# Attention of the second block run beside its projections, and the second layer's memory keys and values made later

### What does this kernel compute?

```python
# layer 1 (retention), layer 2 (dilated): each also has a memory branch
mem_n = rmsnorm(mem, mem_norm_g)
k_mem, v_mem = mem_n @ w_mem_kv[layer]          # 2 x 1024 columns
x = x + concat([o_layer * silu(gate), o_mem * silu(gate_m)]) @ w_out
...
# second block
h, hc = modulate(rmsnorm(x)), modulate(rmsnorm(ctx))
q_da, k_da, v_da, c_q, c_kv, k_rope = split(h @ w_in)     # and of hc
q_mla, kv_mla = rmsnorm(c_q) @ w_uq, rmsnorm(c_kv) @ w_ukv
o_da = softmax(q1 k1) v - lam * softmax(q2 k2) v          # over 256 context + 256 own keys
o_mla = softmax(q_mla k_mla) v_mla
x = x + g1 * (concat([rmsnorm(o_da) * subln_w * 0.8, o_mla]) @ w_o)
h2 = modulate(rmsnorm(x))
x = x + g2 * ((silu(conv(h2 @ w_up_g)) * (h2 @ w_up_u)) @ w_down)
out = rmsnorm(x)
```

### What does the change do?

The linears are put in another order. `mem_b` moves from the start to behind `out_a`: the transposed, split memory rows (`mhi`, `mlo`) are stored to DRAM early and loaded back, and the norm of layer 2's input (`x_norm_b`) becomes a side line beside `mem_b`. `gates_b` is split in two around `mem_q_b`. In the second block `x_q` and `x_kv` are cut into halves by heads, `out_2` into `out_l` (latent heads) and `out_d` (differential heads). The attention is one side line beside `x_k0` to `out_l`: four latent lines abreast, each with a bank of its own, then the two differential lines abreast in the same four banks, one step per unit. GpSimd multiplies the partial output of `out_l` by `g1` and adds the residual; VectorE adds that of `out_d`. The gain `subln_w` goes into the split of the transposed rows. Waits for the end of a linear are taken out of the engines' programs and put where the freed memory is first written (`room_after`). The core of the diff:

```diff
     jobs = [
-        ("mem_b", t["w_mem_kv"][1], KD, blocks_of(0, 2 * MEMW)),
         ("mem_a", t["w_mem_kv"][0], KD, blocks_of(0, 2 * MEMW)),
         ("qkv_a", t["w_in_a"][0], KD, blocks_of(0, 4096)),
         ("gates_a", t["w_in_a"][0], KD, blocks_of(6144, 1024) + blocks_of(7168, 1024) + blocks_of(4096, 2048)),
         ("out_a", t["w_out_a"][0], KM, blocks_of(0, D)),
+        ("mem_b", t["w_mem_kv"][1], KD, blocks_of(0, 2 * MEMW)),
+        ("gates_m", t["w_in_b"][0], KD, blocks_of(4 * D + MEMW, MEMW)),
         ("mem_q_b", t["w_in_b"][0], KD, blocks_of(4 * D, MEMW)),
-        ("gates_b", t["w_in_b"][0], KD, blocks_of(4 * D + MEMW, MEMW) + blocks_of(3 * D, MEMW)),
+        ("gates_d", t["w_in_b"][0], KD, blocks_of(3 * D, MEMW)),
     ]
     for h in range(0, DH, 2):
         jobs += [(f"q_b{h}", t["w_in_b"][0], KD, pair_q(h)), (f"kv_b{h}", t["w_kv"], KD, pair_kv(h))]
@@ -182,13 +183,18 @@
         ("out_b", t["w_out_b"][0], KM, blocks_of(0, D)),
         ("ctx_tail", t["w_in_2"][0], KD, [[(3456, 320)]]),
         ("ctx_kv", t["w_in_2"][0], KD, blocks_of(1024, 2048)),
+        ("x_tail", t["w_in_2"][0], KD, [[(3072, 512)], [(3584, 192)]]),
         ("ctx_ukv", t["w_ukv_2"][0], KR // P, ukv),
-        ("x_tail", t["w_in_2"][0], KD, [[(3072, 512)], [(3584, 192)]]),
-        ("x_q", t["w_in_2"][0], KD, blocks_of(0, 1024)),
+        ("x_q0", t["w_in_2"][0], KD, blocks_of(0, BLK)),
         ("x_uq", t["w_uq_2"][0], QR // P, uq),
         ("x_ukv", t["w_ukv_2"][0], KR // P, ukv),
-        ("x_kv", t["w_in_2"][0], KD, blocks_of(1024, 2048)),
-        ("out_2", t["w_o_2"][0], KD, blocks_of(0, D)),
+        ("x_k0", t["w_in_2"][0], KD, blocks_of(1024, BLK)),
+        ("x_v0", t["w_in_2"][0], KD, blocks_of(2048, BLK)),
+        ("x_q1", t["w_in_2"][0], KD, blocks_of(BLK, BLK)),
+        ("x_k1", t["w_in_2"][0], KD, blocks_of(1024 + BLK, BLK)),
+        ("x_v1", t["w_in_2"][0], KD, blocks_of(2048 + BLK, BLK)),
+        ("out_l", t["w_o_2"][0][AH * P:], LH, blocks_of(0, D)),
+        ("out_d", t["w_o_2"][0][:AH * P], AH, blocks_of(0, D)),
         ("up", t["w_up_2"][0], KD, [[(f * BLK + h * FF, BLK)] for f in range(FF // BLK) for h in range(2)]),
         ("down", t["w_down_2"][0], KF, blocks_of(0, D)),
...
-        room_after = {("mix_b", 0): f"kv_b{DH - 2}", ("mix_b", 4): "late_b"}
-
-        LATE = {name: 1 for name in ("cq", "ck", "da", "h2", "out")}
+        room_after = {("mix_b", 0): f"kv_b{DH - 2}", ("mix_b", 4): "late_b", ("mix_a", 0): "gates_a", ("hb", 0): "out_a",
+                      ("hx", 0): "out_b", ("h2", 0): "out_d", ("mix_d", 0): "x_v1"}
+
+        LATE = {name: 1 for name in ("cq", "ck", "lat", "da", "h2", "out")}
 
         def pairs_of(name):
...
-        def pe_latent():
-            for h in range(LH):
+        def pe_latent(i):
+            bank, tt = mla_bank[i], i % 2
+            q = slice(tt * P, (tt + 1) * P)
+            yield from pe.wait_ge(hi, ("kr_x", 0))
+            yield from pe.wait_ge(lo, ("cq", 1))
+            yield from pe.wait_ge(lo, ("ck", 0))
+            yield from pe.wait_ge(ada_d, ("sum", ADA_BLOCKS - 1))
+            yield from pauses(i % 3)
+            for h in range(i // 2, LH, 2):
                 half = slice((h % 2) * ROPE, (h % 2 + 1) * ROPE)
                 yield from pe.wait_ge(taken_a, ("x_uq", h // 2))
                 for job in ("ctx_ukv", "x_ukv"):
-                    yield from pe.wait_ge(taken_a, (job, 3))
-                    yield from pe.wait_ge(taken_d, (job, 3))
-                yield from pe.wait_ge(hi, ("kr_x", 0))
-                for tt in range(NT):
-                    q = slice(tt * P, (tt + 1) * P)
-                    if (h, tt) != (0, 0):
-                        yield from pe.wait_ge(mla_d, (h, 0, "out") if tt else (h - 1, 1, "out"))
-                    else:
-                        yield from pe.wait_ge(lo, ("ck", 0))
-                    nc.tensor.matmul(psS[:, 0, :], qnT[:, h, q], knT[:, h, :], start=True, stop=False)
-                    nc.tensor.matmul(psS[:, 0, :], qrT[half, h // 2, q], krT[half, :], start=False, stop=True).then_inc(
-                        *mla_p.mark((h, tt, "scores")))
-                    yield PAUSE
-                    yield PAUSE
-                    yield from pe.wait_ge(mla_a, (h, tt, "exp"))
-                    for c in range(4):
-                        ins = nc.tensor.transpose(psT[:, c * P:(c + 1) * P], pl[:, c * P:(c + 1) * P], ident[:, :])
-                    ins.then_inc(*mla_p.mark((h, tt, "turned")))
-                    yield PAUSE
-                    yield PAUSE
-                    yield from pe.wait_ge(mla_d, (h, tt, "turned"))
-                    for c in range(4):
-                        ins = nc.tensor.matmul(psS[:, 0, 0:P], pTl[:, c * P:(c + 1) * P], vml[:, c, h * P:(h + 1) * P],
-                                               start=(c == 0), stop=(c == 3))
-                    ins.then_inc(*mla_p.mark((h, tt, "out")))
-                    yield PAUSE
+                    yield from pe.wait_ge(taken_a, (job, h // 2))
+                    yield from pe.wait_ge(taken_d, (job, h // 2))
+                if h >= 2:
+                    yield from pe.wait_ge(mla_d, (h - 2, tt, "out"))
+                nc.tensor.matmul(bank, qnT[:, h, q], knT[:, h, :], start=True, stop=False)
+                nc.tensor.matmul(bank, qrT[half, h // 2, q], krT[half, :], start=False, stop=True).then_inc(*mla_p.mark((h, tt, "scores")))
+                yield PAUSE
+                yield from pe.wait_ge(mla_a, (h, tt, "exp"))
+                for c in range(4):
+                    ins = nc.tensor.transpose(bank[:, c * P:(c + 1) * P], pl[i][:, c * P:(c + 1) * P], ident[:, :])
+                ins.then_inc(*mla_p.mark((h, tt, "turned")))
+                yield PAUSE
+                yield from pe.wait_ge(mla_d, (h, tt, "turned"))
+                for c in range(4):
+                    ins = nc.tensor.matmul(bank[:, 0:P], pTl[i][:, c * P:(c + 1) * P], vml[:, c, h * P:(h + 1) * P], start=(c == 0), stop=(c == 3))
+                ins.then_inc(*mla_p.mark((h, tt, "out")))
+                yield from pauses(2)
+
+        def pe_mix_l():
+            for n in range(pairs_of("mix_l")):
+                yield from pe_turn("mix_l", n)
+                yield PAUSE
 
         def pe_differential(tt):
             q = slice(tt * P, (tt + 1) * P)
-            bank = da_bank[tt]
-
-            def scores(h):
+            first, second = da_scores[tt]
+            yield from pauses(2 * tt)
+            for n in range(pairs_of("mix_l")):
+                yield from pe.wait_ge(lo, ("mix_l", n))
+            for h in range(AH):
+                for job in (f"x_q{h // 4}", f"x_k{h // 4}"):
+                    yield from pe.wait_ge(taken_a, (job, 0))
+                    yield from pe.wait_ge(taken_d, (job, 0))
                 if h:
-                    for i in range(2):
-                        yield from pe.wait_ge(da_a, (tt, h - 1, "exp", i))
+                    yield from pe.wait_ge(da_a, (tt, h - 1, "turned"))
+                    yield from pe.wait_ge(da_d, (tt, h - 1, "out"))
                 for i in range(2):
                     nc.tensor.matmul(da_scores[tt][i], qdaT[i * HALF:(i + 1) * HALF, h, q], kdaT[i * HALF:(i + 1) * HALF, h, :],
                                      start=True, stop=True).then_inc(*da_p.mark((tt, h, "scores", i)))
-
-            yield from scores(0)
-            for h in range(AH):
-                yield from pauses(3)
-                if h + 1 < AH:
-                    yield from scores(h + 1)
-                yield PAUSE
+                yield from pauses(3 if h < AH // 2 else 2)
                 yield from pe.wait_ge(da_d, (tt, h, "weights"))
-                if h:
-                    yield from pe.wait_ge(da_d, (tt, h - 1, "out"))
                 for c in range(4):
-                    ins = nc.tensor.transpose(bank[:, c * P:(c + 1) * P], p1[tt][:, c * P:(c + 1) * P], ident[:, :])
+                    ins = nc.tensor.transpose(first[:, c * P:(c + 1) * P], p1[tt][:, c * P:(c + 1) * P], ident[:, :])
                 ins.then_inc(*da_p.mark((tt, h, "turned")))
                 yield PAUSE
-                yield PAUSE
                 yield from pe.wait_ge(da_a, (tt, h, "turned"))
+                yield from pe.wait_ge(taken_a, (f"x_v{h // 4}", 0))
+                yield from pe.wait_ge(taken_d, (f"x_v{h // 4}", 0))
                 for c in range(4):
-                    ins = nc.tensor.matmul(bank[:, 0:P], wT[tt][:, c * P:(c + 1) * P], vda[:, c, h * P:(h + 1) * P],
+                    ins = nc.tensor.matmul(second[:, 0:P], wT[tt][:, c * P:(c + 1) * P], vda[:, c, h * P:(h + 1) * P],
                                            start=(c == 0), stop=(c == 3))
                 ins.then_inc(*da_p.mark((tt, h, "out")))
                 yield PAUSE
-                yield PAUSE
-
-        def in_turn(lane, parts, first=0):
-            lines = [[part] for part in parts]
-            for _ in range(first):
```

(208 more changed lines are left out.)

418 lines of the change are left out of this document (204 added, 214 removed).

### What did one profiled run look like?

How to read it: one execution, slowest core, us unless ns; L and a number is a source line. 1 busy time by engine, 2 the same in 40 slices (tenths; PEclk the granted TensorE clock), 3 DMA queues, 4 the chain that set the end, 5 groups by cost and what they waited for, 6 DMA issues and landing times.

```text
span 3415.1 us, 49447 instructions
## 1 busy us (share of the span) xinstructions
PE 3283.8 (96%) x20586; PEld 2939.2 (86%) x20586; DVE 2147.1 (63%) x2966; ACT 1448.1 (42%) x1849; POOL 181.1 (5%) x268
## 2 busy tenths in 40 slices
PE   7999999999999999999999999999878999999998
PEld 7988888778899999999998878876547999999786
DVE  6778767766656565655566666564565666666444
ACT  5433444445434333333334454442344444444343
POOL 1100000111000000000000100000000000000000
PEclk9999999999999999999999999999989999999999
DMA  7777766787676777777766746653216566666765
GB/s 271 252 240 244 228 188 200 247 262 234 194 243 214 227 224 214 214 226 227 212 214 205 256 165 195 183 145 109 77 60 197 163 183 185 181 184 184 229 193 159
DMA packets 412674, 685.29 MB, mean 201 GB/s; under 512 B 29425, under 2 KB 192241, under 8 KB 411681
## 3 DMA queue, kind: packets, MB, share of 16 engines
q1 hardware_dynamic: 377216, 551.90, 52.0%
q0 software_dynamic: 35232, 130.22, 12.5%
HBM read 671.52 MB, written 10.50 MB: 200 GB/s over the span
## 4 chain that ended last, share of the span: by engine, by line
PE 89%; DVE 5%; ACT 3%; DMA 1%; issue 1%; POOL 0%; ACTq 0%; DVEq 0%; POOLq 0%
PE lin L574 15%; PE lin L576 14%; PE lin L575 14%; PE lin L565 13%; PE lin L567 13%; PE lin L566 13%; DVE wlo L1481 1%; ACT whi L946 1%; PE psS L706 1%; PE psS L684 1%; PE psS L527 1%; PE psM L596 1%; PE psS L790 0%; PE psS L789 0%; DMA raw<-in_w_in 0%
## 5 line engine op out<-in xcount | busy, mean ns | idle before, releaser
L1481 DVE TENSOR_TENSOR wlo<-raw,whi 128x1024 fp32r<-128x1024 f32 (+2 forms) x1056 | 1279.1, 1213 | 1110.2 <-ACT whi L946 1106.5
L946 ACT ACTIVATE whi<-raw 128x1024 fp32r<-128x1024 f32 (+2 forms) x1056 | 1107.0, 1049 | 1552.0 <-PE lin L576 910.0
L565 PE MATMUL lin<-h2hi,whi 128*128 128x256 f32 x1408 | 400.3, 284 | 3.1 <-DVE h2lo L1504 3.1
L567 PE MATMUL lin<-h2hi,wlo 128*128 128x256 f32 x1408 | 399.6, 284 | 0.0
L566 PE MATMUL lin<-h2lo,whi 128*128 128x256 f32 x1408 | 399.6, 284 | 0.0
L565 PEld LDWEIGHTS lin<-h2hi,whi 128*128 128x128 f32 x1408 | 271.6, 193 | 3.5 <-DVE h2lo L1504 3.5
L566 PEld LDWEIGHTS lin<-h2lo,whi 128*128 128x128 f32 x1408 | 271.5, 193 | 0.0
L567 PEld LDWEIGHTS lin<-h2hi,wlo 128*128 128x128 f32 x1408 | 271.4, 193 | 0.0
L1572 DVE SCALAR_TENSOR_TENSOR acc_x<-raw_ada,csil,acc_x 128x512 f32<-128x512 f32 x360 | 268.1, 745 | 0.0
L565 PE MATMUL lin<-hbhi,whi 128*128 128x256 f32 x896 | 259.6, 290 | 3.0 <-DVE hklo L1515 3.0
L574 PE MATMUL lin<-whi,hahi 128*128 128x512 f32 x640 | 257.4, 402 | 4.8 <-DVE halo L1511 4.1
(11 more groups left out here) (468 smaller groups left out, 6653.7 us busy)
## 6 DMA issues: line engine op xcount, KB each, us to landing
raw_ada<-in_w_ada POOLq DMA_DIRECT2D x192, 512.0 KB, 5.1
raw<-in_w_kv SPq DMA_DIRECT2D x384, 256.0 KB, 3.1
raw<-in_w_up SPq DMA_DIRECT2D x176, 512.0 KB, 3.6
raw<-in_w_in_a SPq DMA_DIRECT2D x128, 512.0 KB, 4.2
raw<-in_w_in_b SPq DMA_DIRECT2D x96, 512.0 KB, 4.2
raw<-in_w_in SPq DMA_DIRECT2D x88, 512.0 KB, 3.8
raw<-in_w_down SPq DMA_DIRECT2D x88, 512.0 KB, 4.2
raw<-in_w_mem_kv SPq DMA_DIRECT2D x64, 512.0 KB, 4.8
```

The costliest lines, as they stand in the source:

```text
L565: nc.tensor.matmul(out, wh, xhi[:, k, :], start=begins, stop=False)
L567: ins = nc.tensor.matmul(out, wl, xhi[:, k, :], start=False, stop=ends)
L946: return nc.scalar.activation(out, in_, ACT.Copy)
L1481: nc.vector.tensor_tensor(wlo[:, j, 0:n], raw[:, u % RAW_SLOTS, 0:n], whi[:, j, 0:n].bitcast(F32), ALU.subtract).then_inc(*split.mark(u))
```

### How fast was the old version?

| | before |
|---|---|
| median of 3 runs | 3412.05 us |
| profiled execution | 3416.43 us, span 3415.1 us |
| TensorE matmul busy | 3283.8 us (96%) |
| VectorE busy | 2147.1 us (63%) |
| ScalarE busy | 1448.1 us (42%) |
| chain that ended last | TensorE 89%, VectorE 5%, ScalarE 3%, DMA 1%, issue 1% |
| granted TensorE clock, whole span | 0.985 |

### What happened to the run time?

The edit saved 0.73% of the run time.

The changed kernel takes 3389.7 us (median of 4 runs, 3385.4 to 3392.6), the kernel before 3414.2 us beside it: 24.5 us less, a ratio of 0.9927 with a 95% interval of 0.9910 to 0.9945. Forecast were 55 us less: 3357 us, in a range up to 3388 us.

The account below looks back on a forecast made before the run. TensorE, busy for 96% of the span, was taken to bound the kernel nearly everywhere. Savings of 37 + 7 + 12 + 5 = 61 us, less 6 us, gave 55 us, hence 3357 us, range 3335 to 3388 us.

Parts of the forecast that it names:

- reserve: Whole kernel: 6 us set against the savings, for side steps not ready in TensorE's fixed order and 4 MB out and back.
- 37 us where the differential heads ran alone: End of attention, 2437 to 2545 us: beside linears it costs about 62 us, 46 less; 9 kept back, 37 saved.
- 7 us at the latent heads: Stretch 2275 to 2437 us: TensorE idles 10.8 us on one latent line; four lines should return about 7.
- 12 us at the norm behind the first layer: Norm behind first layer's output: 8.9 us idle, about 6 from clock; memory linear beside it saves 12 of 15.
- 5 us of waits at stage ends: Stage ends: waits for split weights are 11.9 us in all; first-write waits should save 5.
- The counter-case: Some 60 side steps each stall TensorE by 2 us, all gain gone, about 3420 us; no chance of its own given.
- The 9 us behind the last head: End of attention: last head, root, scaling, two transposes and splits still precede the last projection's first unit; 9 us left.
- The 62 us of the forecast: End of attention, 108 us: TensorE busy 74 us at clocks 0.90, 0.87, 0.50, so roughly 62 us at full clock.

### Why was the prediction wrong?

The forecast was 3357 us, from a sum of four savings less a reserve: 37 us where the differential heads ran alone, 7 us at the latent heads, 12 us at the norm behind the first layer, 5 us of waits at stage ends, minus 6 us. The change made the kernel faster as forecast, but by 24.5 us instead of 55. What made it faster is mainly that the attention runs beside linears: by the profiled executions, which differ by 31 us, 23 us of that lie there and 8 us in the first two layers, and with the attention drained before the last latent projection 12 of the 24.5 us were lost again (3403.4 us).

**The step that failed** is the first: that beside units of linears the heads cost only TensorE's work in them, about 62 us of the 108 us that they took alone, plus 9 us for the norm at the end. Together with the latent heads that made 44 us; the traces show 23.3 us between the end of the context's keys and values and the end of the attention's output projection. The latent heads did their part: no idle time of TensorE beside them. The missing 20 us are in the differential heads. TensorE's program has a fixed order, so a linear beside a head fills the head's waits only as long as the head's next step is ready when its turn comes. It was not: beside the latent heads' output projection a step of both lines by one head took 19.2 us, where it takes 11.5 us alone and four units of a linear 11.1 us. By the forecast it would have been about 17 us, an estimate: 11.1 us, and 6 us of TensorE's work for such a step in the kernel before (39.9 us of busy time at a clock of 0.87 in 60 us, one step each 10.4 us). In each line one head is in flight, and its way leads through three engines in turn; on ScalarE and VectorE its steps stand behind the splitting of the next unit.

**What showed it.** These runs leave work out that the result needs, and show only what that work cost. Letting the exponentials start on the scores, with VectorE's maxima kept as load but waited for by nobody, took the kernel from 24.5 to 34.4 us below before; leaving that load out as well gave nothing more (33.4). So it is the length of the way and not the load of the maxima. Shifting the second line by one step only moved the waits to other steps (3389.9 us). With GpSimd's product and sum of the residual cut to 8 of 512 columns on top, the kernel came to 44.5 us below before (3371.9 us, interval 0.9860 to 0.9890, clear of the change's), and a head to 16.8 us. GpSimd's work, which the change added beside the heads, cost some 6 us alone (30.7 us below before; the intervals overlap, and the trace shows 3 us) and 10 us once the way was shorter. These two, the long way of a head and GpSimd's work beside it, are the main cause of the shortfall: without them the stretch falls from 450.7 to 438.0 us, and 36.0 of the 44 us forecast for the attention are there. What holds the other 8 us stays open. More heads in flight in each line, the other way out, was not tried.

**The reserve was the mis-sized term.** It named the mechanism, side steps that are not ready when TensorE reaches them, and put it at 6 us with the DMA included. The two causes measured 12.7 us in the traces and 18 to 20 us in the medians. The counter-case, 2 us of stall in each of some 60 steps, was too dark: TensorE waited for about 17 us among the heads up to the end of the latent heads' output projection, a third of a microsecond per step. It was also added up wrong: 120 us of stall against 61 us of savings would give about 3471 us and not 3420.

**The 9 us behind the last head** were about right. Between the last unit of the latent heads' projection and the first of the differential heads' lay 25 us, more than forecast, since the side line has more steps than there are units. But fewer steps did not pay (3387.2 against 3389.7 us with one step less for the first four heads, within the noise; 3376.1 against 3371.9 us where both causes were out): the heads' work in it only moved forward, and 10.6 us remained, the end of the last head and the norm.

**The norm behind the first layer** gave back more than forecast where it stood: the stage from its linear to the gates fell by 18.9 us, against 12. But 11 us of this were lost earlier, 8.5 of them in the two memory projections (129.7 and 94.3 us in the new places, 215.5 us for both before); 7.8 us stay. The loss is in the first: from its first unit it takes 104.7 us, where each of the two took 95 us before on average, and the second takes no more than that. The first now has the norms of the memory rows and of the first layer's input beside it alone, where two projections shared them. In it the chain of waits goes through the load of a small table (3.6 us) and a load of weights that took 11.6 us, in the stretch in which the 2 MB stores of the turned memory rows run. Which of these made it was not tried.

**The waits at stage ends** gave nothing: TensorE's waits for split weights were 14.2 us after and 11.9 before, and from the second layer's gates to the end of the context's keys and values the kernel takes 0.2 us more, through the feed-forward 0.4 us less. The forecast had taken half of those waits for the waits in the program that were to be removed; with these removed, the traces show as much waiting. The removal was not tried by itself.

TensorE's busy time is a rough measure of its work: in the latent heads' output projection it is 64.7 us in the change and 63.5 us without the two causes, for nearly the same matmuls, in 73.8 and 66.3 us. The 62 us of the forecast were made from busy times of this kind; if they overstate the work, the saving was forecast too small, so this does not explain the shortfall.

The Trainium skill, "Perfetto Trace Analysis", section "Identifying the Most-Contended Engine", holds that matmul busy time is a poor measure of how close TensorE is to its limit, since its instructions are pipelined. The trace agrees: the stretch that waits shows 1.2 us more of busy time for the same work.

### What carries over to other kernels?

Work that is put beside a dense stream costs its own engine time only if each of its steps is ready in its turn. Add up the way of one item through all engines, with the other duties that stand ahead of it in each program, and compare it with the time that the stream needs between two steps; if the way is longer, shorten it: shifting or dropping steps only moved the waits here. Putting more items in flight would be the other way; it was not tried on the differential heads, but beside the four latent lines TensorE had no idle time. An engine that was idle is not free either: look what its work holds up on its neighbour.

### What did the runs show of the hardware?

GpSimd's sums over 128x512 floats (1.3 us each) hold some of VectorE's steps beside them: a product of one column took 1.00 instead of 0.16 us, a scaling of 512 columns 1.45 instead of 0.49 us, a split of a unit 2.35 instead of 1.23 us, and a pair of GpSimd's sums 3.55 instead of 2.52 us. Maxima read from PSUM (0.68 us) and reciprocals of one column (0.15 us) kept their time beside them. In the kernel before, without GpSimd's arithmetic, none of the 1056 splits took over 1.5 us.

The Trainium skill, "SBUF — State Buffer", section "Who interferes with whom", states that VectorE and GpSimd share one pair of SBUF ports as an exclusive lock: an instruction of VectorE with two SBUF inputs, or in a two-port mode, waits until a GpSimd instruction that has the pair is through. The traces agree for the product and the split, which have two inputs in SBUF: they are long only where GpSimd's sums run. That the scaling runs in a two-port mode no view here shows. With GpSimd's work cut to 8 columns no step of VectorE beside it was long, and the latent heads' output projection fell from 76.5 to 66.3 us, the exponentials starting on the scores in both.
